# Reordering the front of a two-layer decoder kernel: two more modulation tiles on VectorE, one projection moved behind the first route

### What does this kernel compute?

```python
for layer in range(2):
    mod = silu(c) @ ada_w[layer] + ada_b[layer]          # 6 * 1024 wide
    sh1, sc1, g1, sh2, sc2, g2 = split(mod, 6)
    h = rms_norm(x, g_mix) * (1 + sc1) + sh1
    if layer == 0:                                       # q, k, v, u: 512 columns each
        q, k, v, u = split(h @ ab_w_in)
        y = concat(attention(qknorm(q), qknorm(k), v), pool(u)) @ ab_w_out
    else:
        y = short_gated_conv(h, w_in, conv_w, w_out)
    x = x + g1 * y
    h = rms_norm(x, g_ffn) * (1 + sc2) + sh2
    # PEER: 8 heads, scores against 2 x 128 keys, top 16 of each half, top 16 of the 256 sums
    # per token 128 experts: rows u_e, v_e gathered from a table of 16384 x 2048
    x = x + g2 * sum_k( g_k * gelu(u_e . h) * v_e )
```

### What does the change do?

The two tiles 0 and 1 of the modulation move from TensorE to VectorE. `("in", 2, 1)`, the second half's projection to the attention's values, moves from the front's end to the first route; `("in", 3, 1)` takes its place. The second half's two `qkT` go between norm and transposes of the first half's FFN input. All four `hrep` (the copies of the FFN input that the dots read) come behind the first `relay`, and the second half's `pool` and `poolout` behind them. The scratch and two projection pieces get other tiles of the ring, and the first nine fetches wait accordingly.

```diff
--- before.py
+++ after.py
@@ -49,7 +49,7 @@
 IN_TILES = 4
 CONV_PAIRS = KC // 2
 
-VECTOR_PARTS = ((0, 2), (0, 3), (0, 4))
+VECTOR_TILES = [(0, i) for i in (0, 1, 4, 5, 6, 7, 8, 9)]
 
 SHARED = 4
 ROW_PARTS = (2, 5)
@@ -68,8 +68,6 @@
     def mods(layer, parts):
 
         tiles = [2 * part + half for part in parts for half in range(2)]
-        if (layer, parts[0]) in VECTOR_PARTS:
-            return [s for i in tiles for s in (("dmod", layer, i, 0), ("dmod", layer, i, 1), ("mod", layer, i))]
         steps = [("modpart", layer, tiles[0])]
         for this, after in zip(tiles, tiles[1:]):
             steps += [("modpart", layer, after), ("mod", layer, this)]
@@ -168,17 +166,20 @@
 
 
 
-    d = iter([s for part in (2, 3, 4) for s in mods(0, (part,)) if s[0] == "dmod"])
-    order = [("norm", 0, 0)] + mods(0, (0, 1)) + normed(0, 0)[1:]
-    order += [("in", 0, 0), ("norm", 1, 0), next(d), ("in", 1, 0), next(d)] + normed(1, 0)[1:]
-    order += [("qknorm", 0), ("mod", 0, 4), ("in", 2, 0), next(d), ("qkT", 0, 0), ("qkT", 0, 1), next(d), ("in", 3, 0)]
-    order += [("score", 0, 0), ("mod", 0, 5), ("pool", 0), ("score", 0, 1), next(d), ("in", 0, 1), ("probT", 0, 0), next(d)]
-    order += [("poolout", 0), ("value", 0, 0), ("mod", 0, 6), ("in", 1, 1), next(d), ("probT", 0, 1), ("qknorm", 1), next(d)]
-    order += [("value", 0, 1), ("outp", 0, 0), ("mod", 0, 7), ("attout", 0), next(d), ("in", 2, 1), ("attT", 0), next(d)]
-    order += [("outp", 0, 1), ("mod", 0, 8), next(d), ("in", 3, 1), next(d), ("out", 0, 0), ("out", 0, 1), ("mod", 0, 9)]
-    order += [("outread", 0, 0), ("outread", 0, 1)] + normed(0, 1)
-    order += queries(0, [0]) + between(routing(0, [0]), queries(0, [1]) + replicas(0), 1)
-    order += [("qkT", 1, i) for i in range(2)] + [("pool", 1), ("poolout", 1)]
+    d = iter([("dmod", *tile, half) for tile in VECTOR_TILES for half in range(2)])
+    order = [next(d), ("norm", 0, 0), next(d), ("mod", 0, 0), next(d), next(d), ("modpart", 0, 2), ("mod", 0, 1)]
+    order += [("modpart", 0, 3), ("mod", 0, 2), ("mod", 0, 3)] + normed(0, 0)[1:]
+    front = [("in", 0, 0), ("norm", 1, 0), next(d), ("in", 1, 0), next(d)] + normed(1, 0)[1:]
+    front += [("qknorm", 0), ("mod", 0, 4), ("in", 2, 0), next(d), ("qkT", 0, 0), ("qkT", 0, 1), next(d), ("in", 3, 0)]
+    front += [("score", 0, 0), ("mod", 0, 5), ("pool", 0), ("score", 0, 1), next(d), ("in", 0, 1), ("probT", 0, 0), next(d)]
+    front += [("poolout", 0), ("value", 0, 0), ("mod", 0, 6), ("in", 1, 1), next(d), ("probT", 0, 1), ("qknorm", 1), next(d)]
+    front += [("value", 0, 1), ("outp", 0, 0), ("mod", 0, 7), ("attout", 0), next(d), ("in", 3, 1), ("attT", 0), next(d)]
+    front += [("outp", 0, 1), ("mod", 0, 8), next(d), next(d), ("out", 0, 0), ("out", 0, 1), ("mod", 0, 9)]
+    order += front
+    order += [("outread", 0, 0), ("outread", 0, 1), ("norm", 0, 1)]
+    order += [("qkT", 1, 0), ("qkT", 1, 1)] + normed(0, 1)[1:]
+    order += queries(0, [0]) + between(routing(0, [0]), [("in", 2, 1)] + queries(0, [1]), 1)
+    order += replicas(0) + [("pool", 1), ("poolout", 1)]
     lane([("wg", 0, 0)] + routing(0, [1]), 0, 3)
     for n in range(VISITS * GG):
         order += [("gather", *divmod(n, GG))] + at[n]
@@ -190,6 +191,7 @@
         nth[stage] = counts[stage[0]] = counts.get(stage[0], -1) + 1
     routes = [stage for stage in order if stage[0] == "route" and stage[3] == 2]
     keys_in_order = [stage for stage in order if stage[0] == "key"]
+    summed_tiles = [stage for stage in order if stage[0] == "mod"]
     queries_in_order = [stage for stage in order if stage[0] == "query"]
 
 
@@ -331,18 +333,18 @@
         carry = flat_at(5900, 2 * KC, "p (k t) -> p k t", k=KC)
 
 
-        qk = ring[:, RING - 1, :].rearrange("p (c n) -> p c n", c=CHUNKS)
-        sq = ring[:, RING - 2, 0:1024]
-        utok = ring[:, RING - 2, 1024:2048].rearrange("p (c n) -> p c n", c=CHUNKS)
-        poolm = ring[:, RING - 3, 0:1536].rearrange("p (w g t) -> p w g t", w=3, g=GROUPS)
-        poolw = ring[:, RING - 3, 1536:2048].rearrange("p (g t) -> p g t", g=GROUPS)
-        dT = ring[:, RING - 4, 0:1024].rearrange("p (c g t) -> p c g t", c=CHUNKS, g=GROUPS)
+        qk = ring[:, 2, :].rearrange("p (c n) -> p c n", c=CHUNKS)
+        sq = ring[:, 3, 0:1024]
+        utok = ring[:, 3, 1024:2048].rearrange("p (c n) -> p c n", c=CHUNKS)
+        dT = ring[:, 5, 0:1024].rearrange("p (c g t) -> p c g t", c=CHUNKS, g=GROUPS)
+        poolm = ring[:, 6, 0:1536].rearrange("p (w g t) -> p w g t", w=3, g=GROUPS)
+        poolw = ring[:, 6, 1536:2048].rearrange("p (g t) -> p g t", g=GROUPS)
 
         def w_in_at(n):
 
             if n < 4:
                 return hrep[:, n // 2, n % 2 * 2:n % 2 * 2 + 2, :].rearrange("p b d -> p (b d)")
-            return ring[:, n - 4, :]
+            return ring[:, (7, 8, 0, 1)[n - 4], :]
 
         cand = sb("cand", [P, 2, PK * PK])
         cand, cand2, s2 = cand[:, 0, :], cand[:, 1, :], cand[:, 1, 0:NKEY]
@@ -539,13 +541,17 @@
                 v, g = divmod(n, GG)
                 if g % HG == 0:
                     wait_read(pool, "relay", v, g // HG)
-                if n < 4:
-                    wait_full(pool, "in", 2 + n // 2, 1)
-                elif n < LEAD:
+                if n < 2:
+                    wait_full(pool, "in", 3, 1)
+                elif n == 2:
+                    wait_full(pool, "qkT", 1, 1)
+                elif n == 5:
                     wait_full(pool, "poolout", 1)
+                elif n in (3, 6):
                     wait_full(pool, "pool", 1)
-                    wait_full(pool, "qkT", 1, 1)
-                else:
+                elif 7 <= n < LEAD:
+                    wait_full(pool, "in", 2, 1)
+                elif n >= LEAD:
                     wait_summed(pool, n - LEAD)
                 for s in range(GS):
                     u = GS * n + s
@@ -589,7 +595,7 @@
 
             def modpart(layer, i):
 
-                if i == 0 and layer == 0:
+                if nth["modpart", layer, i] == 0:
                     pe.wait_ge(silu_step, 4)
                 bank = open_bank("modpart", layer, i)
                 for half in range(2):
@@ -604,21 +610,22 @@
             def mod_(layer, i):
 
                 n = MOD_TILES * layer + i
-                if (layer, i // 2) in VECTOR_PARTS:
+                if (layer, i) in VECTOR_TILES:
                     pe.wait_ge(mod_added, nth["dmod", layer, i, 1] + 1)
                 else:
                     wait_read(pe, "modpart", layer, i)
                 bank = open_bank("mod", layer, i)
+                sums = modsum[:, i % 2, :]
                 if n == 0:
                     pe.wait_ge(mod_consts, 32)
                 if i // 2 in ROW_PARTS:
-                    nc.tensor.matmul(bank[:, :], ones[:, 0:1].to_broadcast([P, P]), modsum[:, i % 2, :],
+                    nc.tensor.matmul(bank[:, :], ones[:, 0:1].to_broadcast([P, P]), sums,
                                      start=True, stop=False)
                     last = nc.tensor.matmul(bank[:, :], ident[0:MOD_ROWS, n:n + 1].to_broadcast([MOD_ROWS, P]),
                                             adab[0:MOD_ROWS, :], start=False, stop=True)
                 else:
                     for j in range(4):
-                        last = nc.tensor.matmul(bank[:, j:j + 1], modsum[:, i % 2, j * P:(j + 1) * P], ones[:, 0:1],
+                        last = nc.tensor.matmul(bank[:, j:j + 1], sums[:, j * P:(j + 1) * P], ones[:, 0:1],
                                                 start=True, stop=True)
                 last.then_inc(full_of("mod", layer, i), 1)
 
@@ -870,9 +877,9 @@
 
                 wait_full(act, "modpart", layer, i)
                 n = MOD_TILES * layer + i
-                before = [s for s in nth if s[0] == "mod" and nth[s] == nth["mod", layer, i] - 2]
-                if before:
-                    wait_full(act, *before[0])
+                before = summed_tiles.index(("mod", layer, i)) - 2
+                if before >= 0:
+                    wait_full(act, *summed_tiles[before])
                 nc.scalar.activation(modsum[:, i % 2, :], bank_of("modpart", layer, i)[:, :], ACT.Copy)\
                     .then_inc(free_of("modpart", layer, i), 1)
 
@@ -1074,9 +1081,11 @@
 
 
                 r = entry["dmod", layer, i, half]
-                if half == 0:
-                    before = [s for s in nth if s[0] == "mod" and nth[s] == nth["mod", layer, i] - 2]
-                    wait_full(dve, *before[0])
+                before = summed_tiles.index(("mod", layer, i)) - 2
+                if half == 0 and before >= 0:
+                    wait_full(dve, *summed_tiles[before])
+                elif half == 0:
+                    dve.wait_ge(silu_step, 4)
                 wait_wring(dve, r)
                 w = weights_at(r, "p (q n) -> p q n", q=4)
                 for q in range(4):
```

### What does the profiler show before the change?

One profiled execution on the slowest core, in us unless ns is written; L12 is line 12 of the kernel. 1 busy time (PEld: TensorE's weight loads), 2 busy tenths in 40 slices (PEclk: granted clock), 3 DMA queues, 4 the chain that ended last, 5 costly groups with the idle time before them and its releaser, 6 DMA issues.

```text
span 1692.2 us, 19596 instructions
## 1 busy us (share of the span) xinstructions
PE 1176.9 (70%) x6696; PEld 483.0 (29%) x6696; DVE 1057.1 (62%) x2444; ACT 475.1 (28%) x1499; POOL 609.5 (36%) x548
## 2 busy tenths in 40 slices
PE   6986686767757677677757688776676766655565
PEld 2545331222313224333213256322222211100100
DVE  2553667665455575666676674676467777777744
ACT  1302533222223232222233321232233322332221
POOL 0000334544223434334344432344344544444441
PEclk8998787779868868877878799987787766677766
DMA  9754989999999999999999999999999999999995
GB/s 383 284 196 142 395 315 422 421 421 421 421 421 421 420 421 420 420 418 420 421 421 421 417 420 418 410 394 422 422 421 421 421 422 420 419 421 421 422 420 231
DMA packets 92856, 667.87 MB, mean 395 GB/s; under 512 B 10428, under 2 KB 10940, under 8 KB 11860
## 3 DMA queue, kind: packets, MB, share of 16 engines
q0 software_dynamic: 73728, 536.90, 76.7%
q1 hardware_dynamic: 19028, 129.71, 19.1%
HBM read 665.52 MB, written 1.05 MB: 394 GB/s over the span
## 4 chain that ended last, share of the span: by engine, by line
DMA 39%; PE 32%; DVE 15%; issue 6%; ACT 5%; POOL 1%; ACTq 0%; DVEq 0%; POOLq 0%; SPq 0%
DMA t_ring<-in_uv,t_ids 36%; PE p_t L783 6%; PE p_a L838 5%; DVE t_ring L1268 5%; PE p_b L838 4%; PE p_a L765 3%; PE p_b L649 2%; PE p_a L649 2%; ACT L1022 1%; PE p_b L765 1%; DMA t_wring<-in_w_conv 1%; POOL t_ring L552 1%; ACT t_wt L1028 1%; PE p_t L821 1%; PE p_a L746 1%
## 5 line engine op out<-in xcount | busy, mean ns | idle before, releaser
L552 POOL DMA_INDIRECT t_ring<-in_uv,t_ids x512 | 573.4, 1120 | 1054.1 <-PE p_a L838 473.1
L1268 DVE CUSTOM_DVE_ANT_0 t_ring<-t_ring,t_hrep 128x1024 f32<-128x1024 f32 x512 | 629.6, 1247 | 436.5 <-DMA t_ring<-in_uv,t_ids 274.5
L838 PE MATMUL p_b<-t_ring,t_wt 128*32 128x512 f32 x1024 | 347.7, 847 | 236.1 <-ACT t_wt L1028 234.2
L838 PE MATMUL p_a<-t_ring,t_wt 128*32 128x512 f32 x1024 | 318.7, 767 | 219.6 <-ACT t_wt L1028 218.6
L1022 ACT ACTIVATE t_gel<-t_dots 128x1 f32<-128x1 f32 x512 | 102.7, 201 | 637.0 <-DVE t_dots L1268 629.0
L1028 ACT ACTIVATE t_wt<-t_wg,t_gel 128x32 f32<-128x32 f32 x512 | 164.5, 321 | 104.9 <-PE p_a L838 34.7
L838 PEld LDWEIGHTS p_b<-t_ring,t_wt 128*32 128x32 f32 x1024 | 42.5, 125 | 483.4 <-ACT t_wt L1028 479.8
L838 PEld LDWEIGHTS p_a<-t_ring,t_wt 128*32 128x32 f32 x1024 | 41.8, 120 | 402.1 <-ACT t_wt L1028 386.3
L783 PE MATMUL p_t<-t_hT,t_wring 128*128 128x128 f32 (+1 forms) x768 | 126.1, 326 | 3.5 <-ACT t_hT L905 2.3
L783 PEld LDWEIGHTS p_t<-t_hT,t_wring 128*128 128x128 f32 x768 | 113.4, 203 | 31.7 <-issue 23.3
L1022 ACT ACT_TABLE_LOAD x35 | 44.9, 1283 | 55.0 <-DVE t_dots L1268 54.8
(11 more groups left out here) (170 smaller groups left out, 1032.8 us busy)
## 6 DMA issues: line engine op xcount, KB each, us to landing
t_wring<-in_ada SPq DMA_DIRECT2D x48, 1024.0 KB, 9.5
t_wring<-in_w_q SPq DMA_DIRECT2D x24, 1024.0 KB, 10.7
t_wring<-in_w_conv SPq DMA_DIRECT2D x24, 1024.0 KB, 11.0
t_wring<-in_w_out SPq DMA_DIRECT2D x16, 1024.0 KB, 8.8
t_ring<-in_uv,t_ids POOLq DMA_INDIRECT x512, 18.1
t_hrep<-in_w_in SPq DMA_DIRECT2D x4, 1024.0 KB, 11.5
t_ring<-in_w_in SPq DMA_DIRECT2D x4, 1024.0 KB, 23.1
t_x<-in_x SPq DMA_DIRECT2D x1, 1024.0 KB, 7.5
```

The lines of the kernel that those rows point to most:

```text
L552: nc.gpsimd.indirect_dma_start(out=ring[:, u % RING, :], out_offset=None, in_=a[f"uv{v // CHUNKS}"], in_offset=bass.IndirectOffsetOnAxis(a ...
L838: last = nc.tensor.matmul(bank[BLK * b:BLK * b + BLK, :], wt[:, n % 2, s, :], ring[:, u % RING, D + half * NT:D + (half + 1) * NT], start= ...
L1268: last = nc.vector.tensor_tensor_reduce(out=ring[:, u % RING, 0:D], in0=ring[:, u % RING, 0:D], in1=hrep[:, v % CHUNKS, u % QUAD, :], scal ...
```

### How fast was the old version?

| | |
|---|---|
| measured, median of 3 runs | 1696.7 us (1696.28 to 1697.83) |
| the profiled execution's own time, its span | 1693.97 us, 1692.2 us |
| granted TensorE clock, mean | 0.788 |
| busy share PE, DVE, ACT, POOL | 70%, 62%, 28%, 36% |
| DMA moved | 667.87 MB, mean 395 GB/s |
| indirect fetches | 512, 536.90 MB |
| DMA share, 0 to 60 us in steps of 20 us | 0.91, 1.00, 1.01 |
| DMA share, 60 to 160 us in steps of 20 us | 0.48, 0.47, 0.63, 0.72, 0.27 |
| DMA share, 160 to 260 us in steps of 20 us | 0.71, 1.01, 0.90, 0.77, 0.95 |
| DMA share and GB/s, 300 to 400, 400 to 800, 1200 to 1600 us | 1.01 each; 421, 420, 421 |
| first head's scores copied, its route starts on VectorE | 153.13 us, 153.55 us |
| TensorE starts the first head's relay | 163.78 us |
| TensorE during 157.85 to 168.29 us | the eight `hrep` half-tiles, 8.0 us of matmuls |
| 1 MB query or ada weight, issue to landing, 100 to 140 us | median 4.9 us |

### What was expected?

The prediction took the DMA engines as the bound from 260 us on, at about 421 GB/s, so only the gathers' start counts. Its terms, +1.2 - 3.7 + 1.1 + 1.8 = +0.4 us, gave 1697 us, range 1692 to 1701.5.

### Did it help?

The edit cost 0.58% of the run time.

The changed kernel takes 1706.23 us (median of 5 runs, 1704.56 to 1708.32) against 1696.55 us for the kernel before: ratio 1.0058, 95% interval 1.0043 to 1.0072. It is slower by about 9.7 us. The forecast was 1697 us, with 1701.5 us as its upper bound.

What follows compares the result with a forecast made beforehand.

Steps and rivals of the forecast that it cites:

- Only the moment at which the gathers get going can move the end.: From 260 us on the DMA engines are always busy at about 421 GB/s; a shorter front gives its microseconds one for one.
- The start, taken as +1.2 us: Start of the kernel: weight ring released no earlier, the last half-tile shares the DMA with one issued just before; 1.2 us longer.
- The front, taken as -3.7 us: End of the front: loses a 7.13 us projection and a 0.61 us wait, but output projections meet their weights; 3.7 us saved.
- The route, taken as +1.1 us: Behind the first scores: TensorE does projection, query and key before the relay, against 10.2 us on VectorE; 1.1 us longer.
- Behind the relay, taken as +1.8 us: Relay to first gate product: all replicas (8.0 us), the pooling (2.04 us), six waiting fetches instead of five; 1.8 us longer.
- The strongest way to the other side: Faster, about 1692 us: weights land in time, the whole 7.7 us is saved; faster by over 0.2% had chance 0.31.

### Why was the prediction wrong?

**The main cause.** The kernel became slower, by 9.7 us (ratio 1.0058, 1.0043 to 1.0072), chiefly because all four replicas of the FFN input (the copies that the dots read) now stand behind the first relay. Two of them had been made in the first route's shadow. With that move alone made in the kernel before, it took 1702.83 us, a ratio of 1.0045 (1.0028 to 1.0063). While VectorE does the first route, TensorE has nothing that the ids need. Before the change it made half of the replicas there, for nothing; with the move alone it sat idle for 5.72 us ahead of the relay and made them behind it, the first of them at a granted clock of 0.51. There something waits for them wherever they stand: placed ahead of the pooling they delay the fetches that need the pooled tiles' room, placed behind it they delay the first dots, which read them. With the pooling put first, the gate product began at 182.55 us, and the first GELU still came only at 187.49 us. The second part is the start: tiles 0 and 1 on VectorE alone made the kernel take 1698.92 us, a ratio of 1.0015 (1.0006 to 1.0024).
The two parts, 0.45% and 0.15%, come to 0.60% against the 0.58% measured, but their intervals leave room for some 4 us of other things, and the traces show such things, which roughly cancel. The projection in the route makes the time from the first key product to the relay 2.4 us longer, and the earlier transposes cost about 2 us ahead of it. Behind the relay about 1.9 us of transposes are gone, and the first waiting fetch no longer waits for the pooling's output (1.8 us). The projection's place in the front gave back nothing. No run moves half of the replicas back within the whole change, so its shares are not measured one by one.

**"Only the moment at which the gathers get going can move the end."** This held. In nine profiled executions of nine orders of the front, the first product with v rows began at 182.03 to 197.50 us, and the span less that time was 1508.5 to 1511.5 us each time. From 400 us on the DMA share was 1.01 at 420 to 421 GB/s before and after.

**The start, taken as +1.2 us.** It had been reasoned that VectorE needs about 3.1 us for each half-tile, so the weight ring runs no faster, and that the last half-tile shares the DMA with another. That mechanism was right: the last half-tile came 7.17 us after its release instead of 4.83 us. The two traces differ by 5.5 us at the first projection (41.48 against 35.98 us), but the four other traces with the old start show the first projection at 39.83, 39.87, 39.87 and 39.25 us; in the trace of before, two modulation sums took 1.05 us each where theirs took up to 1.87 us, and its last weight product began at 27.57 us, theirs at 29.06 to 29.81 us. The new start gave 41.48, 41.70 and 41.96 us, and once, with the faster sums, 39.25 us. At like sums it costs 1.6 to 2.7 us, and by time about 2.5 us. The term was low by about 1 us. Taken out of the whole change, the new start gave back 0.23% rather than 0.15%, within the intervals.

**The front, taken as -3.7 us.** This step failed, and it is the largest miss that every trace repeats. The prediction took the 7.13 us projection out of the front's end, less a wait of the output projections for their weights. The projection did leave, but the first output projection came only 2.6 us earlier against the start of the first input projection, since TensorE waited 4.4 us for the output weights, which are asked for when earlier slots of the three-slot ring come free. The wait of about 5 us had been foreseen; the lower clock after it had not. The first output projection took 5.62 us instead of 3.43 us, at a granted clock of 0.51 for its first 4 us, which is the lower of the two levels, 1.2 GHz. In the three other executions with this order it took 6.4 to 6.7 us behind waits of 4.4 to 4.6 us. The projection that remained in the middle also took 10.16 us instead of 8.88 us, but that belongs to this execution (clock 0.70 against 0.79): in the three others with this order it took 8.6 to 8.9 us. From the first input projection to the last modulation sum 0.6 us were gained. Over all nine traces it is 96.4 to 97.7 us with the projection out and 96.7 to 97.5 us with it in: nothing. With both projections back in their old places the key product was 0.4 us later and the time was 1704.72 us (ratio 1.0053, 1.0036 to 1.0070), the same as the change within the interval.
That the clock falls in the wait agrees with the Trainium skill, "TensorE: Matmul & The Clock Gate", Part 1, where an idle TensorE goes back to its throttled state and activity releases it; this trace shows 0.51 behind a 4.4 us wait and 1.00 from 133.5 us on.

**Between the front and the key product, left out of the sum.** The moved transposes of the second half share the banks of the transposes of the FFN input, and ScalarE copies them only behind the norm's row. So the latter began 9.9 us behind the last modulation sum instead of 8.8 us; and the first query took 6.08 us instead of 5.32 us. Together 1.9 us. Every trace with the earlier transposes shows it: 20.8 to 21.3 us from the last modulation sum to the key product, with a first query of 6.1 to 6.6 us, against 18.8 to 18.9 us and 5.2 to 5.3 us in the three without. The granted clock was 0.61 in that query, 0.71 before the change. The prediction put nothing for this step.

**The route, taken as +1.1 us.** From the first key product to the relay it was 13.5 us instead of 11.2 us, +2.4 us. TensorE's three pieces (projection, query, key) were sized right (7.0, 3.7 and 0.7 us): it was through with them 12.3 us behind the key product's start, 1.1 us later than the relay had been. But the exponential that the pick needs stands on ScalarE behind the copies of the second head's query and scores. VectorE waited 2.39 us for it and had its last steps still to do (VectorE in the changed kernel):

```profile
172.20 0.16 DVE L1262 RECIPROCAL t_gsum<-t_gsum 128x1 f32<-128x1 f32 x1 [2.39 <-ACT t_egate L1002]
```

So TensorE sat idle for 1.2 us ahead of the relay, which makes up the rest of the 2.4 us. The step that failed is the assumption that only TensorE's order mattered.

**Behind the relay, taken as +1.8 us.** In the two traces this term missed by most, and it is the stretch in which the main cause acts: from the relay to the first gate product it was 23.1 us instead of 16.8 us, +6.4 us. The durations at full clock had been counted nearly right. About 4.0 us of replica matmuls and 1.2 us of a sixth waiting fetch came into the stretch, 1.9 us of transposes and 1.8 us of waiting for the pooling's output went out of it. With the start alone undone the same order took 18.0 us, only 1.3 us more than before the change. What the term lacked is what can happen to work that stands there instead of in the shadow: 3.6 us of gaps stood between the 256 replica matmuls (8.1 us of work), where before the change 0.2 us did behind the relay and 1.9 us in the shadow; and the pooling behind them ran 3.68 us instead of 2.02 us, at a granted clock of 0.54.
The gaps fall into a burst of some 500 short instructions (256 matmuls and as many weight loads). Their length differs from run to run: 0.3 us with the start undone, 1.1 us with the replicas alone late, 3.6 us in the whole change, 2.1 us before the change, none with the start alone changed. Their place does not. The gap stood behind the 221st of the 256 matmuls both before the change (0.22 us) and with the replicas alone late (1.11 us). It stood behind the 245th both in the whole change (3.06 us) and with its projections put back (1.54 us), and behind the 187th in both kernels with start and pooling undone (1.87 and 1.81 us). In each pair TensorE has had the same number of instructions by then. In the whole change the two gaps are 128 matmuls apart, with their weight loads 256 instructions. So a gap belongs to a place in the instruction stream; whether one shows there and how long it is varies (behind the 117th matmul it was 0.57 us in the whole change and nothing with the projections put back). What it waits for, no trace here names. The Trainium skill, "Runtime: NRT & Kernel Launch", "Instruction fetch mechanics", says that an engine's instructions are fetched in blocks of 256 through a DMA queue, mostly hidden; the places fit that, but no run here shows the fetch itself. Running gathers are not needed for a gap: the 1.89 us before the change came ahead of the first fetch, at a DMA share of 0.00.

**The strongest way to the other side** had been named as a faster kernel, with the weights landing in time. They did not land in time: the wait was 4.4 us. Slower by over 0.2% had been given 0.24, and that is what came; no way to a loss of 10 us had been worked out.

**What stays open.** With the start and the pooling's place undone together the ratio was 1.0034 (1.0016 to 1.0052), with the start alone undone 1.0035, with both projections back as well 1.0037 (1.0025 to 1.0050). So the gain of the pooling's place, 0.26% in the whole change, does not add to the start's. One trace each, with gaps and clock that differ between executions, does not settle how the 1 to 2 us parts combine. What the last of these kernels still shares with the whole change is the replicas behind the relay, the earlier transposes and the ring's places.

### What carries over to other kernels?

When one engine waits for a chain on another, as TensorE does for the first route, count what it does in that shadow as free and ask of every move what leaves it: here half of the replicas left it, and the move cost 0.45% by itself. An emptied shadow costs once more, as the engine comes out of it at the lower clock. Work taken out of a row of steps that hang on a small weight ring gives nothing until the ring's releases move too; see which slot's release each load waits for before subtracting a duration. And follow each moved stage on every engine's list, not only on the one that does most of it: here ScalarE's exponential and its copies of the transposes cost 1.2 and 1.1 us. Work in a shadow is also spared what can befall it elsewhere: a gap of 1.89 us there cost nothing, one of 3.06 us behind the relay was in the way.

### What did the runs show of the hardware?

- The same start ran differently in different executions: with the old order of the first stages the first input projection began at 35.98 us once and at 39.25 to 39.87 us four times, with two sums of 1.05 us against up to 1.87 us and a last weight product 1.5 to 2.2 us earlier. A difference of 4 us between two single traces ahead of 40 us is no evidence of a change.
- The 256 replica matmuls had unnamed gaps of 0.3 to 3.6 us among them in eight of nine executions. In three pairs of kernels with equally many instructions ahead, a gap stood at the same place in both (behind the 187th, the 221st and the 245th matmul), and its length differed, by up to 1.5 us.
- The granted clock was 0.51 and 0.54 behind waits or gaps of 3 to 4.4 us, and cost 2.2 us on an output projection of 3.4 us and 1.7 us on a pooling of 2.0 us. Behind 5.7 us of idle time it was 0.50 to 0.51: the pooling took 3.78 us instead of 2.05 us, or the 256 replica matmuls 9.0 us instead of 8.1 us.
